# Two transformer-like blocks on one core: order of expert units, of token tiles and of the RWKV steps, and the store of the output

### What is the reference?

```python
# block 1
h = rmsnorm(x, ln1_w);  p = h @ w_in
y_rw  = rwkv7_mixer(p[..., :RWKV_COLS], ...)      # 8 heads, both directions, with a "bonus" from r, r_k, k
y_gla = gla_mixer(p[..., RWKV_COLS:], ...)
x = x + concat([y_rw, y_gla]) @ w_out
x = x + hier_moe(rmsnorm(x, ln2_w), ...)          # 32 experts of width 512, 2 of them per token
x = rmsnorm(x, ln_f_w)
# block 2
x = attention_layer(x, ...)                        # ends in merged @ w_out
x = x + (silu(xn @ w_gate) * (xn @ w_up)) @ w_down # xn = rms_norm(x), width 3584
x = s5_layer(x, ...)                               # x + z[:, :D] * sigmoid(z[:, D:]), z = y @ w_glu
# second expert layer: 8 experts of width 3584, 2 of them per token
xt = rms_norm(x, norm_g)
top_vals, top_idx = top_k(xt @ w_router, 2);  gates = softmax(top_vals)
x = x + sum over the token's experts e: gate_e * ((silu(xt @ w_gate[e]) * (xt @ w_up[e])) @ w_down[e])
```

### Which lines change?

The order of the 56 units is shifted by two places, so that a wide unit comes first and the last two units are narrow ones; the kind of each unit and the work in it stay. The last expert's four additions each signal the part of `x_sb` that they finish, and the output is stored in four DMAs. The stream of the second expert layer waits for the line-up alone (`lined_up`), no longer for the flag behind it (`route_known`).

```diff
-                    lot = wide if (n + 1) * WIDE // N_E2 > n * WIDE // N_E2 else half
+                    lot = wide if (n + 3) * WIDE // N_E2 > (n + 2) * WIDE // N_E2 else half
...
-            sp.wait_ge(route_known, 2)
+            sp.wait_ge(lined_up, 1)
...
-            sp.wait_ge(out_ready, 1)
-            sp.dma_start(out[0].rearrange("(t p) d -> p t d", p=P), x_sb[:]).then_inc(out_done, 16)
-            sp.wait_ge(out_done, 16)
+            parts = out[0].rearrange("(t p) (c d) -> p t c d", p=P, c=2)
+            for j in range(4):
+                t, c = j // 2, j % 2
+                sp.wait_ge(out_ready, j + 1)
+                sp.dma_start(parts[:, t, c, :], x_sb[:, t, c * 512:c * 512 + 512]).then_inc(out_done, 16)
+            sp.wait_ge(out_done, 64)
...
+                        if k == m.scatters(UNITS + 1)[-1]:
+                            ring.landed(dve, ring.at["z", k] + j)
+                            dve.sem_inc(out_ready, 1)
```

```diff
-            def out_proj(names, n):
+            def out_proj(names, item, norm):
                 for t in range(TT):
                     for c, name in enumerate(names):
...
+                        if (t, c) == (1, 1):
+                            turn(norm, 0)
...
             def last_normed(name):
 
                 mean(name, 1)
-                turned(name, 0, 0)
                 scale(name, 1)
-                turned(name, 0, 1)
-                turned(name, 1, 0)
-                turned(name, 1, 1)
...
                         sum_squares(t, c)
+                        if (t, c) == (1, 0):
+                            turned_tile(name, 0)
...
-            turn_both("moe")
             pe.wait_ge(router_in, 32)
-            for t in range(TT):
-                turned("moe", t)
-                project(V.claim(pe, V.at["route2"] + t)[:, 0:8], wr, t, 0, 8).then_inc(V.filled, 1)
+            route("route2", "moe", 0, 8)
+            turn("moe", 1)
+            route("route2", "moe", 1, 8)
```

```diff
             def bonus():
 
-                pe.wait_ge(kk_sq, 2)
+                pe.wait_ge(rk_ready, 1)
...
-                                  cst("headones")[:, 0:128:64])
+                                  headk[:, k, :])
...
             gates()
             other_half()
+            bonus()
             solved(1)
...
+            own(mul(headk[:, :, :], cst("headones")[:, 0:128:64].unsqueeze(1).to_broadcast([P, 4, 2]),
+                    pcol("r_k", 0, 4).unsqueeze(2).to_broadcast([P, 4, 2])))
...
+            own(mul(kds[:, :, :], kds[:, :, :], pT[:, 0:4, :]))
...
                 if d == 0:
                     sums(1)
-                else:
-                    dve.wait_ge(rw_side, 2)
-                    for k in range(4):
-                        own(stt_(kds[:, k, :], pT[:, k, :], pcol("r_k", k), kds[:, k, :], ALU.mult, ALU.mult))
-                    own.settle()
-                    dve.sem_inc(kk_sq, 1)
...
-            for t in range(TT):
-                pe.wait_ge(tile_mixed, t + 1)
...
+            turn_tile(0)
+            V.landed(pe, V.at["mixT"])
+            mixed_half(0, 0, range(4)).then_inc(wout.filled, 1)
+            turn_tile(1)
+            mixed_half(0, 1, range(4)).then_inc(wout.filled, 1)
+            V.landed(pe, V.at["mixT"] + 1)
+            mixed_half(1, 0, range(4)).then_inc(wout.filled, 1)
+            turn("ln2", 0)
+            mixed_half(1, 1, range(4)).then_inc(wout.filled, 1)
```

More of the change, by code:

```diff
@@ L253, in block_kernel @@
         bon = sb("bon", [P, TT, NH], stack=rw)
+        headk = sb("headk", [P, 4, 2], stack=rw)
         Pc = sb("Pc", [P, DIRS, 4 * NCH], stack=rw)
@@ L316, in block_kernel @@
         gsig = xn[:, 1, 512:1024]
-        gsig2 = hT[:, 4:6, :].rearrange("p a b -> p (a b)")
+        gsig2 = spare[:, 0:2, :].rearrange("p a b -> p (a b)")
         ssm.close()
@@ L387, in block_kernel @@
         kk_sq = sem("kk_sq")
+        rk_ready = sem("rk_ready")
         cum = sem("cum")
@@ L416, in block_kernel @@
         ranked = sem("ranked")
+        lined_up = sem("lined_up")
         route_known = sem("route_known")
@@ L446, in block_kernel, with tile_item, out_item @@
             + [(f"rw{d}_{n}", c) for d in range(DIRS) for n, c in (("l", 8), ("inv", len(inv_at)), ("g", 2), ("r", 2), ("o", 2), ("s", 2), ("y", 2))]
[L447 to L450, removed]
+            + [("mixT", 2), ("ln2", 2), ("route1", 1), ("ln2b", 2), ("route1b", 1), ("rank1", 1),
+               ("att", 4), ("lat", 2), ("q_up", 4), ("kv_up", 4), ("wout2", 3),
+               ("dffn", 2), ("wout2b", 1), ("dffnb", 2), ("ffn", 4 * NFC), ("ssm", 4), ("u", 2), ("glu", 3),
+               ("moe", 2), ("glub", 1), ("route2", 1), ("moeb", 2), ("route2b", 1), ("rank2", 1)])
+        def tile_item(name, t, j=0):
+            return V.at[name + "b"] + j if t and name + "b" in V.at else V.at[name] + 2 * t + j
+        def out_item(name, n):
+            return V.at[name] + n if n < 3 else V.at[name + "b"]
         S_ = Ring(psum[4:8], s_filled, s_emptied, [
@@ L788, in _ @@
                     vw, sw = None, None
-                    sp.wait_ge(v_filled, V.at["wout2"] + 4)
+                    sp.wait_ge(v_filled, V.at["wout2b"] + 1)
                     sp.dma_start(bT[:], a["bT"]).then_inc(ssm_in, 16)
@@ L844, in turn @@
                 for j in range(2):
-                    b = V.claim(pe, V.at[name] + 2 * t + j)
+                    b = V.claim(pe, tile_item(name, t, j))
                     for q in range(4):
@@ L851, in turned, with route @@
             def turned(name, t=TT - 1):
-                V.landed(pe, V.at[name] + 2 * t + 1)
+                V.landed(pe, tile_item(name, t, 1))
+            def route(name, norm, t, n):
+                turned(norm, t)
+                project(V.claim(pe, tile_item(name, t))[:, 0:n], wr, t, 0, n).then_inc(V.filled, 1)
             def turn_both(name):
@@ L1070, in solved @@
                     if l == NLEV - 1:
-                        if d:
-                            bonus()
                         if d == 0:
@@ L1207, in _, with turn_tile @@
                 mixed_half(t, c, range(4, 8))
-            for t in range(TT):
+            def turn_tile(t):
                 pe.wait_ge(tile_mixed, t + 1)
@@ L1213, in _ @@
                 last.then_inc(V.filled, 1)
-                V.landed(pe, V.at["mixT"] + t)
-                for c in range(2):
-                    mixed_half(t, c, range(4)).then_inc(wout.filled, 1)
-            def out_proj(names, n):
+            turn_tile(0)
[8 more added lines that the diff above has]
+            def out_proj(names, item, norm):
                 for t in range(TT):
                     for c, name in enumerate(names):
-                        project(V.claim(pe, n + 2 * t + c)[:, :], arrived(pe, name), t, 0, 512).then_inc(V.filled, 1)
+                        if (t, c) == (1, 1):
+                            turn(norm, 0)
+                        project(V.claim(pe, out_item(item, 2 * t + c))[:, :], arrived(pe, name), t, 0, 512
+                                ).then_inc(V.filled, 1)
             def expert_hidden(parity, loaded, hid, vn, blocks, at=None):
@@ L1244, in expert_down @@
                     for c in range(2):
+                        if norm and (t, c) == (1, 1):
+                            turn(norm, 0)
                         pe.wait_ge(se, sn + 2 * t + c - 3)
@@ L1659, in experts @@
                 either(pe, x, True, dense, *sparse)
-            turn_both("ln2")
             pe.wait_ge(router_in, 16)
-            for t in range(TT):
-                turned("ln2", t)
-                project(V.claim(pe, V.at["route1"] + t)[:, 0:36], wr, t, 0, 36).then_inc(V.filled, 1)
+            route("route1", "ln2", 0, 36)
+            turn("ln2", 1)
+            route("route1", "ln2", 1, 36)
             experts(moe1, V.at["rank1"], quads, gathered)
@@ L1786, in _ @@
             latents.landed(pe, latents.total - 1)
-            out_proj(("p0", "p1"), V.at["wout2"])
-            turn_both("dffn")
+            out_proj(("p0", "p1"), "wout2", "dffn")
+            turn("dffn", 1)
             turned("dffn")
@@ L1800, in _ @@
                 if u:
-                    expert_down((u - 1) % 2, arrivals(u - 1), hid, out_, V.at["ffn"] + 4 * u - 4, S_.at["ffn"] + 4 * u - 4)
+                    expert_down((u - 1) % 2, arrivals(u - 1), hid, out_, V.at["ffn"] + 4 * u - 4, S_.at["ffn"] + 4 * u - 4,
+                                "ssm" if u == NFC else None)
                 if u < NFC:
                     expert_hidden(u % 2, arrivals(u), hid, V.at["ffn"] + 4 * u, (1, 2, 3))
-            turn_both("ssm")
+            turn("ssm", 1)
             turned("ssm")
@@ L1867, in _ @@
                 for c in range(2):
-                    for r, ring in ((1, S_), (0, V)):
-                        b = ring.claim(pe, ring.at["glu"] + 2 * t + c)
+                    if (t, c) == (1, 1):
+                        turn("moe", 0)
```

(95 more changed lines are left out.)

15 lines of the change are left out of this document (6 added, 9 removed).

### What does the profiler show before the change?

The page is one execution under the profiler, slowest core; times in us unless marked ns, Lnnn a source line. Parts: engine busy times, 40 slices in busy tenths (PEclk is TensorE's granted clock), DMA queues, the critical chain, the costliest instruction groups (busy, mean ns, idle before and its releaser), DMA issues.

```text
span 2251.3 us, 29165 instructions
## 1 busy us (share of the span) xinstructions
PE 1979.5 (88%) x12678; PEld 1035.7 (46%) x12678; DVE 736.0 (33%) x1467; ACT 260.6 (12%) x453; POOL 75.8 (3%) x50
## 2 busy tenths in 40 slices
PE   7988977677666678799999886999999999999988
PEld 5778942222222146477677654434334333333322
DVE  4495453233333356411433563101102111121102
ACT  2241101111111115301000001000000000000000
POOL 0043100000000000000000120000000000000000
PEclk9999988777888789999999996999999999999999
DMA  6201169999999752152432003999999999999995
GB/s 237 101 7 40 61 281 403 430 431 430 430 430 432 331 208 113 38 205 112 187 150 112 0 1 142 431 431 423 409 404 379 421 431 430 430 429 431 429 431 244
DMA packets 50981, 645.11 MB, mean 287 GB/s; under 512 B 8192, under 2 KB 10496, under 8 KB 12064
## 3 DMA queue, kind: packets, MB, share of 16 engines
q1 hardware_dynamic: 50848, 643.17, 68.1%
HBM read 642.10 MB, written 1.05 MB: 286 GB/s over the span
## 4 chain that ended last, share of the span: by engine, by line
PE 74%; DMA 12%; DVE 9%; issue 3%; ACT 1%; SPq 0%; POOL 0%; POOLq 0%; DVEq 0%; ACTq 0%
PE ps L839 71%; DMA slot<-in_moe_w_up 12%; DVE xn L2281 1%; PE ps L1454 1%; DVE hT L2281 1%; DVE hact L2281 1%; DVE dense_part L3375 1%; DVE x_sb L2288 0%; PE ps L848 0%; DVE sca L2281 0%; PE ps L1571 0%; ACT hact L1889 0%; DVE sg L2281 0%; PE ps L1005 0%; DVE Rf L2531 0%
## 5 line engine op out<-in xcount | busy, mean ns | idle before, releaser
L839 PE MATMUL ps<-slot,xgT 128*32 128x512 f32 (+2 forms) x2368 | 408.0, 672 | 79.2 <-issue 39.2
L839 PE MATMUL ps<-hT,slot 128*128 128x256 f32 (+1 forms) x1408 | 313.6, 385 | 2.5 <-DVE hT L2281 2.5
L839 PEld LDWEIGHTS ps<-hT,slot 128*128 128x128 f32 (+1 forms) x1408 | 269.5, 192 | 47.8 <-issue 7.4
L839 PEld LDWEIGHTS ps<-slot,xgT 128*32 128x32 f32 (+2 forms) x2368 | 130.9, 133 | 347.8 <-issue 330.0
L839 PE MATMUL ps<-slot,xgh 128*64 128x512 f32 x1120 | 256.3, 600 | 7.3 <-DMA slot<-in_moe_w_up 5.1
L839 PE MATMUL ps<-slot,hTs 128*64 128x512 f32 (+2 forms) x1232 | 253.5, 595 | 0.9 <-DVE hTs L2847 0.9
L839 PEld LDWEIGHTS ps<-slot,hTs 128*64 128x64 f32 (+2 forms) x1232 | 80.4, 132 | 166.6 <-issue 166.6
L839 PEld LDWEIGHTS ps<-slot,xgh 128*64 128x64 f32 x1120 | 76.9, 137 | 148.7 <-issue 141.0
L839 PE MATMUL ps<-slot,hT 128*128 128x512 f32 (+1 forms) x320 | 141.2, 598 | 3.7 <-ACT hT L1889 3.7
L1889 ACT ACTIVATE sgx<-ps 64x512 f32<-64x512 f32 (+2 forms) x56 | 33.2, 593 | 732.3 <-PE ps L839 732.3
L2281 DVE TENSOR_TENSOR hsb<-ps,sgx 64x512 f32<-64x512 f32 (+2 forms) x56 | 38.8, 693 | 236.2 <-ACT sgx L1889 145.4
(11 more groups left out here) (398 smaller groups left out, 1700.0 us busy)
## 6 DMA issues: line engine op xcount, KB each, us to landing
slot<-in_moe_w_up SPq DMA_DIRECT2D x88, 2048.0 KB, 18.0
slot<-in_moe_w_gate SPq DMA_DIRECT2D x88, 2048.0 KB, 15.4
slot<-in_moe_w_down SPq DMA_DIRECT2D x88, 2048.0 KB, 18.5
slot<-in_dffn_w_gate SPq DMA_DIRECT2D x7, 2048.0 KB, 7.6
slot<-in_dffn_w_up SPq DMA_DIRECT2D x7, 2048.0 KB, 12.9
slot<-in_dffn_w_down SPq DMA_DIRECT2D x7, 2048.0 KB, 7.5
slot<-in_w_in_tiles SPq DMA_DIRECT2D x6, 2048.0 KB, 8.3
slot<-in_att_w_in SPq DMA_DIRECT2D x3, 2048.0 KB, 11.7
```

Of the source, the lines that this page charges most:

```text
L839: return nc.tensor.matmul(o, l, r, start=start, stop=stop)
```

### How fast was the old version?

| | |
|---|---|
| time, median of 3 | 2255.21 us (2254.86 to 2255.38) |
| profiled execution: time, span | 2253.04 us, 2251.3 us |
| granted TensorE clock, mean | 0.932 |
| PE / PEld / DVE / ACT / POOL busy | 1979.5 / 1035.7 / 736.0 / 260.6 / 75.8 us |
| DMA moved | 645.11 MB, mean 287 GB/s |

### Faster or slower?

| | before | after |
|---|---|---|
| time, median (4 runs each) | 2255.3 us (2254.86 to 2256.77) | 2229.11 us (2228.52 to 2232.21) |
| profiled execution, span | 2251.3 us | 2227.3 us |
| granted clock, mean | 0.932 | 0.94 |

A forecast was written before the change was run, and what follows sets the result against it. The prediction took the second expert layer's weight stream, then a tail, to bound the kernel where the output is made. Minus 10, 1, 4 and 3 against plus 2 were summed as minus 17: 2238 us, between 2226 and 2248.

The forecast's parts named there:

- the RWKV part: RWKV part: four multiplications of 1.68 us in front of PE go to GpSimd, split exponentials and earlier bonus free more; minus 3.
- the tail: Dependent work of 33.6 us from the last gate and up weights' release to the span's end: about minus 10 together.
- The first expert layer passes on what comes earlier: First expert layer, fed by the stream: passes on the RWKV part's minus 3 if its buffers come free earlier.
- The shorter first part: Tail: the last unit's first part, 7.07 us for a 96-row expert, becomes a 64-row part of 3.65; minus 3.4.
- the store: Tail: the store takes 5.4 us behind the last addition; with a quarter left, an estimated minus 1.5.
- The halved additions: End of the tail: eight additions of 5.36 us for two experts become the last expert's four; minus 2.7.
- The down projection and the copies of its sums: Tail: down projection 5.51 against 3.6, minus 1.9; four copies of 0.69 become one, about minus 1 on the chain.
- Four hand-overs of token tiles: Attention, feed-forward, SSM and experts: turning tile 0 before tile 1 is normalised saves one or two multiplications each; minus 4.
- the early line-up: Behind the router: the weight stream, starting 2.8 us after the line-up is written, no longer waits for the flag; minus 1.
- The wide units' earlier places: Stretch up to 1816 us: wide units two places earlier starve the second expert layer's weight stream a little more; plus 2.
- at worst 21: Weight loads behind wide units slip one 7.07 us part for each of three experts: plus 21, 2259 us; slower 0.03.
- The sum of 17 us: Whole kernel: all terms together minus 17, giving 2238 us; faster by over 0.2% had chance 0.93.

### Why the time lay in the range and two terms of the sum did not hold

The main cause of the measured 26 us is the RWKV part: alone on the kernel before it made 13.3 us (ratio 0.9941, 0.9924 to 0.9958). By its trace that is 6.2 us in direction 0 and 7.6 in direction 1. Nearly all of the first are VectorE operations that got shorter because no GpSimd product runs beside them any more; of the second, 3.9 came when only the times of GpSimd's work were changed, and 3.7 more with the work that moved off the path. The profiled spans, 24.0 us apart, add up with it: 14.2 up to the first router's weights, 3.4 from there through the first expert layer (some 1.6 on the average of all the kernels run), 1.2 lost from attention to SSM, 2.7 at the hand-over to the second expert layer and 4.9 in the tail.

- *The RWKV part was put at minus 3 us: four multiplications of together 1.7 moved to GpSimd, and "some more" from split exponentials and the earlier bonus.* This is the step that failed; by the first router's weights it is 13.8 us with this part alone and 14.2 in the whole change. Only operations that vanish were counted; durations of those that stay were taken as fixed. In the trace before, VectorE's 128x1024 product stood at 3.25 us beside a GpSimd product and at 1.21 us alone six us later, and a 128x512 shift at 2.73 and 0.69. With GpSimd's work only put at other times, and no work moved, the load of the first router's weights, behind the part, came 6.3 us earlier; one overlap stayed in that kernel, and its trace lost 1.5 us in a stretch where executions differ by that much whatever the kernel.
- *A second effect in the same step was missed:* while VectorE was held up, TensorE waited 3.12 us in one piece and was busy only 2.80 of 6 us, and the granted clock fell to 0.50 just as the inverse of direction 1 began. With the overlap put back in the changed kernel, the clock fell again (3.01 of 6 us busy, then 0.50) and that stretch took 5.7 us longer, of which 3.5 were the masks themselves and 1.8 one group of TensorE's products, 5.67 us instead of 3.88.
- *The first expert layer passes on what comes earlier.* Right: 13.8 us won up to the first router gave 13.3 at the end with the RWKV part alone (12.4 between the profiled spans).
- *The tail was put at minus 10 us.* It became 4.9: 33.6 to 28.7. The shorter first part (3.4) came, and the store ended 1.7 us closer to the last addition. The halved additions gave 1.9 instead of 2.7: they now signal each part, and four take 3.44 us where half of the eight before were 2.7. The down projection and the copies of its sums gave 1.4 instead of 2.9 (from the start of the projection to the first addition 7.0 and 5.6 us), as the one copy left now stands between the projection and the scatter. What was left out is the last 96-row expert's scatter: 3.6 us on TensorE, which ran beside the additions before and now stands ahead of the last unit. With the order alone put back the tail was 32.8 us and the kernel about 4 us slower by the ratios (0.9903 against 0.9886, intervals that overlap).
- *Four hand-overs of token tiles at minus 4 us, the early line-up at minus 1.* The line-up made 1.2. The tiles show 3.4 us at the first router, of which some 1.6 are left behind the expert layer (470.6 us with them against 472.2 without, four kernels each), and 1.6 at the second router, while the stretch from attention to SSM grew by 1.2: about 2 in the traces. In the measured times it is about 1 us, which the intervals part neither from zero nor from 4: without them the kernel had a ratio of 0.989 (0.9873 to 0.9906), with them 0.9886 (0.9868 to 0.9903).
- *The wide units' earlier places would cost 2 us, and at worst 21.* They cost nothing: the second stream takes 830.8 us from its first load to the last release in both kernels. The DMA moves 413 and 430 GB/s in its two halves before and 418 and 427 after, so I read it as bound by its bytes, with slower units made up from the two that are buffered; no run tested that reading.

The sum of 17 us (its terms as given make 16.5) against 26 thus holds a term 11 too small, one 5 too large and one of 2 for a cost that did not come. That the time still lay within 2226 to 2248 us is partly luck: with the tail at the 10 us forecast it would have been some 2224 us, an estimate from the measured 2229.1 and the tail's missing 5.1. The mechanism of the largest part of the gain was not in the forecast.

The two rules that bear on this stand in the Trainium skill. "SBUF — State Buffer", section "Who interferes with whom", says that a VectorE instruction with two SBUF inputs contends with a GpSimd instruction that reads SBUF, and one with at most one SBUF input, outside VectorE's two-port modes, does not. The traces agree: `sca<-LN,con` 2.67 for 0.69 us, the reciprocal 6.55 either way, `sca<-ps,con` 0.69 beside GpSimd. "TensorE: Matmul & The Clock Gate", section "What's actually happening", gives 1.2 and 2.4 GHz as the two levels to be seen; the 0.50 and 1.00 of these windows agree with it, and 0.83 and 0.91 can be read as windows that hold both.

### What carries over to other kernels?

Before pricing a change on one engine, look for equal operations on equal shapes with unequal durations: where VectorE's two-operand SBUF products overlap GpSimd's, shift GpSimd's work beside one-operand or PSUM-reading work before moving any of it. An overlap costs what is left of the instruction that started first. Price what the waiting engine loses too, its clock included. When the order of units changes, write down everything that is keyed to a unit's place (here the scatter two places behind), not only the unit's own parts.

### What did the runs show of the hardware?

- Either engine stretches in an overlap, the one whose instruction started second: GpSimd's 128x1024 products took 3.33 to 3.38 us behind VectorE's instead of 2.36, VectorE's 3.25 behind GpSimd's instead of 1.23. The profile shows this as duration, not as idle time, so no list of waits names it.
- The granted clock fell to 0.50 behind six us in which TensorE was busy 2.80 or 3.01 us and waited 3.12 or 2.99 us in one piece; in the kernel with only GpSimd's times changed, with 3.55 us busy in the six from 214 us and waits of 1.14 and 1.40 us, it stayed at 1.00. These are single cases, and they do not part the busy time from the length of the wait.
- Equal work behind an equal wait need not get the same clock: in direction 0 the same group of TensorE's products behind a wait of 2.04 us took 3.88 us in one execution and 5.43 in another with the same RWKV part, with granted clocks of 1.00 and 0.83 from 150 to 160 us. That is 1.5 us between two executions with no edit to that part.
- The same instructions in the first expert layer took 468.9 us in one execution of the changed kernel (first router's weights to the attention's) and 472.2 with only the later units' order put back. Single spans don't settle differences of 2 or 3 us there.
